# Conformer's second part: weights and rows loaded a stage earlier, second-half loads after the first-half fetches, one batch per tile

**Profile.** One profiled execution on the slowest core, in us unless ns is written; L12 is line 12 of the kernel. 1 busy time (PEld: TensorE's weight loads), 2 busy tenths in 40 slices (PEclk: granted clock), 3 DMA queues, 4 the chain that ended last, 5 costly groups with the idle time before them and its releaser, 6 DMA issues.

```text
span 4394.7 us, 64709 instructions; the slowest of 8 cores (4378.5 to 4394.7 us)
## 1 busy us (share of the span) xinstructions
PE 3599.0 (82%) x19869; PEld 1746.3 (40%) x20021; DVE 2742.4 (62%) x3628; ACT 2073.4 (47%) x3548; POOL 858.8 (20%) x993
## 2 busy tenths in 40 slices
PE   4453398976659997799999999899237799999999
PEld 1101244432246653355555444344013355555444
DVE  3433685255546669788888544254568788888322
ACT  0133633134426657566665444334556666666211
POOL 1000000000030000244444100345112244444000
PEclk9998599958955559899999999899669899999999
DMA  6676412358792216555545355344756434423564
GB/s 74 118 199 174 118 19 43 92 183 282 241 259 64 64 59 184 120 96 94 95 71 101 120 177 166 71 116 127 216 147 188 114 73 78 77 58 80 150 175 142
DMA packets 508586, 551.94 MB, mean 126 GB/s; under 512 B 209968, under 2 KB 440184, under 8 KB 490937
## 3 DMA queue, kind: packets, MB, share of 16 engines
q1 hardware_dynamic: 316106, 471.24, 35.3%
q0 software_dynamic: 192144, 76.56, 15.3%
HBM read 422.37 MB, written 201.91 MB: 142 GB/s over the span
## 4 chain that ended last, share of the span: by engine, by line
PE 51%; DVE 21%; DMA 13%; issue 7%; ACT 3%; SPq 3%; DVEq 1%; POOL 0%; ACTq 0%; POOLq 0%; another core or an unknown queue 0%
PE psall L1842 14%; PE psall L1819 14%; PE psall L2026 5%; DVE f_g L1883 3%; DVE f_u L1883 3%; DMA hbuf<-o_rs_h 3%; DVE f_u L1886 3%; DVE f_g L1886 3%; PE psall L737 3%; DMA hbuf<-c_rs_h 2%; DMA BdK<-f_stg 2%; DVE p_t L679 2%; PE psall L389 2%; PE psall L2038 1%; PE psall L745 1%
## 5 line engine op out<-in xcount | busy, mean ns | idle before, releaser
L1819 PE MATMUL psall<-hnT,f_wg 128*128 128x458 bf16 (+1 forms) x3168 | 679.4, 357 | 18.8 <-DMA f_wu<-ffn_w_up 18.8
L1819 PE MATMUL psall<-hnT,f_wu 128*128 128x458 bf16 (+1 forms) x3168 | 677.8, 357 | 0.0
L1805 POOL TENSOR_TENSOR f_stg<-f_g,f_u 128x456 bf16<-128x456 f32 (+1 forms) x396 | 455.9, 1151 | 705.6 <-DVE f_u L1886 687.9
L1842 PE MATMUL psall<-f_wd,f_a 128*128 128x512 bf16 x2501 | 569.3, 381 | 9.4 <-DVE f_u L1886 6.4
L1819 PEld LDWEIGHTS psall<-hnT,f_wg 128*128 128x128 bf16 x3168 | 306.3, 97 | 325.1 <-issue 27.8
L1819 PEld LDWEIGHTS psall<-hnT,f_wu 128*128 128x128 bf16 x3168 | 308.2, 97 | 304.9 <-issue 2.1
L1861 ACT ACTIVATE f_u<-psall,f_fb,f_fw 128x456 f32<-128x456 f32 (+1 forms) x396 | 288.5, 729 | 238.7 <-PE psall L1819 235.8
L1842 PEld LDWEIGHTS psall<-f_wd,f_a 128*128 128x128 bf16 x2560 | 249.8, 98 | 304.0 <-issue 10.7
L1580 DVE SCALAR_TENSOR_TENSOR f_rs_t<-psall,f_rs_s,f_rs_gg 128x1024 f32<-128x1024 f32 x64 | 82.2, 1284 | 390.8 <-ACT f_rs_s L1548 390.8
L1867 ACT ACTIVATE f_g<-f_g 128x456 f32<-128x456 f32 (+1 forms) x396 | 230.7, 583 | 183.1 <-DVE f_g L1886 151.3
L1861 ACT ACTIVATE f_g<-psall,f_fb,f_fw 128x456 f32<-128x456 f32 (+1 forms) x396 | 286.8, 724 | 57.1 <-PE psall L1819 36.0
(11 more groups left out here) (245 smaller groups left out, 5984.3 us busy)
## 6 DMA issues: line engine op xcount, KB each, us to landing
actT<-f_stg SPq DMA_DIRECT2D x40, 1024.0 KB, 3.9
f_a<-actT SPq DMA_DIRECT2D x32, 1280.0 KB, 8.5
f_rs_h<-hbuf SPq DMA_DIRECT2D x64, 512.0 KB, 4.8
m_w<-w_mod POOLq DMA_DIRECT2D x48, 512.0 KB, 7.7
f_dec<-c_decay SPq DMA_DIRECT2D x16, 1024.0 KB, 10.4
BdK<-f_stg SPq DMA_DIRECT2D x64, 256.0 KB, 2.6
pn_h<-x SPq DMA_DIRECT2D x32, 512.0 KB, 3.2
Bd<-h_stg SPq DMA_DIRECT2D x64, 256.0 KB, 2.7
```

Source lines behind the costliest of these rows:

```text
L1805: pool.tensor_tensor(out=stg[j % 2][:, s:s + n], in0=gu[i % 4][0][:, 0:n], in1=gu[i % 4][1][:, 0:n], op=ALU.mult).then_inc(fu_a.h, 1)
L1819: mm = pe.matmul(ps[m % NB][:, 0:n + 2], wgu[j % 3][half][:, kc, :], hnT[:, kc, s:s + n + 2], start=(kc == 0), stop=(kc == KC - 1))
L1842: mm = pe.matmul(rs.y(i)[:, hf * 512:(hf + 1) * 512], lt, wd[:, j, hf * 512:(hf + 1) * 512], start=(j == 0), stop=(j == NFF - 1))
```

**Timings so far.**

| what | value |
|---|---|
| time, median of 3 runs | 4410.01 us (4408.73 to 4410.45) |
| the profiled execution: time, span of its slowest core | 4396.21 us, 4394.7 us |
| busy share of the span, PE / DVE / ACT / POOL | 82% / 62% / 47% / 20% |
| granted TensorE clock, mean of core 0 | 0.893 |
| the second part, first to last of its chain | about 3109 to 3456 us |
| VectorE, four operations of one tile (L1580, L1584, L1589, L1593) | 1283 + 1265 + 1378 + 1286 ns |
| VectorE, multiply of one batch (L2287), on `hnT` slots | 2406 ns |
| ScalarE, one table load (L2256 and L1545, three each) | 1283 ns |
| store of a residual tile, issue to landing (median) | 5.0 us |
| first scale of a tile in the loop (L1542) | starts at 3206.01 us |

**Computes.**

```python
def conformer_conv(t, w_pw1, b_pw1, w_dw, b_dw, ln_g, ln_b, w_pw2, b_pw2):
    a, g = jnp.split(t @ w_pw1 + b_pw1, 2, axis=-1)
    u = a * jax.nn.sigmoid(g)
    u = dwconv(u, w_dw, b_dw)
    u = jax.nn.silu(layer_norm(u, ln_g, ln_b))      # second part: from here
    return u @ w_pw2 + b_pw2
...
y = conformer_conv(hn, ...)
h = h + gate1 * rms_norm(y, g_mix_post[layer])
hn = rms_norm(h, g_ffn_pre[layer]) * (1 + scale2) + shift2
```

**Modification.**

- `wp2` and two of the three broadcast rows of `Residual` are loaded during stage a, into tiles that live through both stages; the third row is loaded at the start of stage b.
- In the first half a refill of a `u2` slot follows its store for the first three batches; the refills behind batches 5 to 7, which bring second-half data, and the residual rows of tiles 2 and 3 are issued after the last first-half fetch.
- A fetch takes one batch in one transfer, with 256 tokens of each phase, for both halves; the second half's `u3T` lies over the `u2` tiles that stayed in SBUF.
- The eight second-half batches run one behind each of tiles 0 to 7; their fetches are issued two at a time in turns 8 to 11 of the loop.

```diff
+        def load_row(tile, l, row):
+            sp.dma_start(out=tile[:], in_=modrow[l, row:row + 1, :].partition_broadcast(128)[:, 0, :]
+                         ).then_inc(rs_g.h, 16)
...
         def phase_conformer_a: sp_ca
                     for j in range(8):
+                        if j == 2:
+                            load_row(rows[0], 1, 2)
+                            load_row(rows[1], 1, 3)
...
         def phase_conformer_a: pool_ca
+                            if j in (3, 5):
+                                hf = j // 2 - 1
+                                pool.dma_start(out=wp2[:, :, hf * 512:(hf + 1) * 512], in_=wsl(cf_w_pw2, hf * 512, 512)
+                                               ).then_inc(cb_w.h, 16)
...
         def phase_conformer_b
-                u3T = [sb("c2_u3T%d" % i, [128, KC, 8, 128], BF16, st) for i in range(2)]
+                u3T = [sb("c2_u3T", [128, KC, 8, 256], BF16, st)[:],
+                       u2all[:].rearrange("p a g n -> p (a g n)").bitcast(BF16).rearrange("p (k q n) -> p k q n", k=KC, q=8)]
...
-                among = {1: (8, 9, 10, 11), 4: (12, 13, 14, 15)}
+                among = {it: 8 + it for it in range(8)}
...
                     def fetch(k):
-                        c = CF_ORDER[k]
+                        h, c = chunk(k)
                         sp.wait_ge(cb_u3d[k % 2].h, cb_u3d[k % 2].dma(k // 2 + 1))
-                        for qd in range(2):
-                            sp.dma_start(out=u3T[qd][:, c], in_=u3d[0, c * 128:(c + 1) * 128, :, qd * 128:qd * 128 + 128]
-                                         ).then_inc(cb_u3T[qd].h, 16)
+                        sp.dma_start(out=u3T[h][:, c], in_=u3d[h, c * 128:(c + 1) * 128]).then_inc(cb_u3T[h].h, 16)
...
+                    load_row(rs.sh, 1, 4)
                     for k in range(8):
                         store(k)
+                        if k < 3:
+                            refill(k)
                         if k >= 1:
                             fetch(k - 1)
-                        if k == 4:
-                            rs.sp_rows(1, 2)
-                            for i in range(4):
-                                rs.sp_load(i, hbuf)
+                        if k >= 6:
+                            rs.sp_load(k - 6, hbuf)
                     fetch(7)
+                    for k in (5, 6, 7):
+                        refill(k)
+                    for i in (2, 3):
+                        rs.sp_load(i, hbuf)
                     for it in range(32):
-                        if it == 10:
-                            for b in range(2):
-                                sp.wait_ge(cb_u3d[b].h, cb_u3d[b].dma(8))
-                        if it in (10, 15):
-                            qd = 2 if it == 10 else 3
-                            sp.wait_ge(cb_u4.h, cb_u4.at(8 * (qd - 1)))
-                            for kc in range(KC):
-                                sp.dma_start(out=u3T[qd % 2][:, kc], in_=u3d[1, kc * 128:(kc + 1) * 128, :,
-                                                                             (qd - 2) * 128:(qd - 1) * 128]
-                                             ).then_inc(cb_u3T[qd].h, 16)
                         rs.sp_store(it, hbuf)
-                        for k in among.get(it, ()):
-                            store(k)
+                        if it in among:
+                            store(among[it])
+                            refill(among[it])
+                        if 8 <= it < 12:
+                            fetch(2 * it - 8)
+                            fetch(2 * it - 7)
                         if it + 4 < 32:
                             rs.sp_load(it + 4, hbuf)
...
                     for it in range(36):                       # act_cb
                         rs.act_step(it, cb_y, 1)
-                        for k in among.get(it, ()):
-                            silu(k)
+                        if it in among:
+                            silu(among[it])
...
                     for it in range(33):                       # dve_cb
                         rs.dve_step(it)
-                        for k in among.get(it, ()):
-                            norm(k)
+                        if it in among:
+                            norm(among[it])
```

More of the change, by code:

```diff
@@ L1473, in build, with __init__ @@
         nm_ev = Sig(nc, "nm_ev")
+        def load_row(tile, l, row):
+            sp.dma_start(out=tile[:], in_=modrow[l, row:row + 1, :].partition_broadcast(128)[:, 0, :]
+                         ).then_inc(rs_g.h, 16)
         class Residual:
-            def __init__(self, st, tag, norm, rows_in, rows_out, turn, junk=None):
+            def __init__(self, st, tag, norm, rows_in, rows_out, turn, junk=None, rows=None):
                 self.norm, self.rows_in, self.rows_out, self.turn = norm, rows_in, rows_out, turn
-                self.gg = sb(tag + "_gg", [128, D], F32, st)
+                if rows is None:
+                    rows = [sb(tag + "_r%d" % i, [128, D], F32, st) for i in range(1 if norm is None else 3)]
+                self.gg = rows[0]
+                if norm is not None:
+                    self.gs, self.sh = rows[1:]
                 self.hin = [sb(tag + "_h%d" % i, [128, D], F32, st) for i in range(4)]
@@ L1486, in __init__ @@
                 if norm is not None:
-                    self.gs = sb(tag + "_gs", [128, D], F32, st)
-                    self.sh = sb(tag + "_sh", [128, D], F32, st)
                     self.hn = [sb(tag + "_hn%d" % i, [128, D], BF16, st) for i in range(3)]
@@ L1494, in sp_rows @@
             def sp_rows(self, l, row):
-                sp.dma_start(out=self.gg[:], in_=modrow[l, row:row + 1, :].partition_broadcast(128)[:, 0, :]
-                             ).then_inc(rs_g.h, 16)
+                load_row(self.gg, l, row)
                 if self.norm is not None:
                     nl, r0, r1 = self.norm
[L1499 to L1502, removed]
+                    load_row(self.gs, nl, r0)
+                    load_row(self.sh, nl, r1)
             def sp_load(self, i, hsrc):
@@ L1932, in cf_load, with phase_conformer_a @@
                          .rearrange("g p n -> p g n")).then_inc(cb_u2[d % 3].h, 16)
-        def phase_conformer_a(S1, S2, u2s, cb_u2):
+        def phase_conformer_a(S1, S2, u2s, rows, wp2, cb_u2, cb_w):
             ca_c = Sig(nc, "ca_c")
@@ L2099, in phase_conformer_a, with phase_conformer_b @@
                 barrier()
-        def phase_conformer_b(S1, S2, u2s, cb_u2):
+        def phase_conformer_b(S1, S2, u2all, u2s, rows, wp2, cb_u2, cb_w):
             cb_c = Sig(nc, "cb_c")
             cb_bp = Sig(nc, "cb_bp")
-            cb_w = Sig(nc, "cb_w")
             cb_bps = Sig(nc, "cb_bps")
@@ L2114, in phase_conformer_b @@
             cb_u3d = [Sig(nc, "cb_u3d%d" % i) for i in range(2)]
-            cb_u3T = [Sig(nc, "cb_u3T%d" % i) for i in range(4)]
+            cb_u3T = [Sig(nc, "cb_u3T%d" % i) for i in range(2)]
             cb_u4 = Sig(nc, "cb_u4")
@@ L2122, in phase_conformer_b @@
                 ones = sb("c2_one", [65, 128], BF16, st)
-                wp2 = sb("c2_w", [128, KC, D], BF16, st)
                 mean, var, rstd = S1, S2, S2
                 u3 = [sb("c2_u3%d" % i, [128, 8, 256], BF16, st) for i in range(2)]
-                u3T = [sb("c2_u3T%d" % i, [128, KC, 8, 128], BF16, st) for i in range(2)]
+                u3T = [sb("c2_u3T", [128, KC, 8, 256], BF16, st)[:],
+                       u2all[:].rearrange("p a g n -> p (a g n)").bitcast(BF16).rearrange("p (k q n) -> p k q n", k=KC, q=8)]
                 u4 = [sb("c2_u4%d" % i, [128, KC, 128], BF16, st) for i in range(2)]
-                rs = Residual(st, "c2_rs", (1, 3, 4), rows_in_turn, rows_in_turn, turns[:, 1, :])
-                among = {1: (8, 9, 10, 11), 4: (12, 13, 14, 15)}
+                rs = Residual(st, "c2_rs", (1, 3, 4), rows_in_turn, rows_in_turn, turns[:, 1, :],
+                              rows=[*rows, sb("c2_r2", [128, D], F32, st)])
+                among = {it: 8 + it for it in range(8)}
                 qones = rs.hin[3][:, 0:128]
@@ L2151, in store, with refill @@
                                      in_=u3[k % 2][:]).then_inc(cb_u3d[k % 2].h, 16)
+                    def refill(k):
+                        h, c = chunk(k)
                         if c < 6 and 6 * h + c + 3 < 12:
@@ L2193, in pool_cb @@
                 def pool_cb():
-                    for hf in range(2):
-                        pool.dma_start(out=wp2[:, :, hf * 512:(hf + 1) * 512], in_=wsl(cf_w_pw2, hf * 512, 512)
-                                       ).then_inc(cb_w.h, 16)
                     b0, b1, bm = rs.tmp[0][0:1, :], rs.tmp[1][0:1, :], rs.hn[0][0:1, :]
@@ L2214, in gather @@
                     def gather(i):
-                        if i % 8 == 0:
-                            pool.wait_ge(cb_u3T[i // 8].h, cb_u3T[i // 8].dma(8))
+                        if i % 16 == 0:
```

(13 more changed lines are left out.)

**Effect.** Run time stayed within half a per cent, up by 0.22%.

The changed kernel takes 4421.65 us (median of 20 runs) against 4410.23 us of the kernel before (20 runs): ratio 1.0022, 95% interval 1.0014 to 1.003, some 10 us slower. The interval lies clear of no change, but on both sides of the 0.2% that the prediction drew as its line.

The account below looks back on a forecast made before the run. No single engine was taken to bind the some 350 us between last convolution and second feed-forward. 53 us lost, 20 and 18 won made 15 us slower, less a microsecond: 4424 us predicted, range 4410 to 4436.

Parts of the forecast that it names:

- the 0.2% that the prediction drew as its line: Whole time: slower by over 0.2% given chance 0.71, within 0.2% 0.19, faster by over 0.2% 0.10.
- First gather some 20 us earlier: Start of stage b: about 7 MB moved away and whole 4 KB rows fetched, gather at about 3179, 20 us won.
- A turn of about 19.5 us: Residual loop: one batch per tile puts everything in series; eight turns some 152 us, store 8 after 158 against 105.
- the SiLUs: Within each residual-loop turn: eight SiLUs of 587 ns, 4.7 us of the turn.
- Table loads count in full in each turn: Residual-loop turn: scale with its table load 3.1 us and SiLU's table load 1.3, both in series.
- Stores 8 to 27 at 5.45 us each with cheap fetches: Later residual loop: SyncE's store-then-load pace, 19 turns and eight cheap fetches about 109 us against 127, 18 won.
- Stage a has room for the moved loads: Stage a, ahead of the second part: takes in the moved loads, with no time counted for it.
- The sum, 15 us slower: Whole change: 53 us lost in the turns, 20 won at the gather and 18 at later stores.
- a lighter opening: Opening: a microsecond taken off the 15 us slowdown.
- The strongest way to the other side: Gather 28 us earlier, turns 17 us as table loads hide under VectorE: about 4397; faster by over 0.2% given 0.10.

**Why the prediction was right.**

The main cause of the slowdown is the lock between ScalarE and VectorE that one second-half batch per tile makes: within a turn of the tile loop each waits for the other. A turn takes 18.3 us though each engine works about half of it. Below, the loop is the time from the first to the last scale of a tile, the opening that from stage b's first matmul to the first gather, both as means over the cores. Putting the batches back into two runs of four took 49.0 us off the loop; leaving one per tile but moving its SiLU one turn later took 60.1 us off, with the same work done; and one batch per tile alone, in the kernel before, lengthened the loop by 46.8 us. The rest of the change, its loads and fetches, really saves time, some 23 us ahead of the first gather and 13 to 15 in the loop, but less than the batches' order costs.

Point by point:

- *First gather some 20 us earlier, because about 7 MB of loads leave its way and the fetches move whole rows.* Right: the opening went from 87.4 to 64.3 us, 23.1 won. The two causes, fewer loads and longer rows, were not tried apart. The fetches of the second part did become long rows: packets under 512 bytes fell from 35741 (3060 to 3460 us) to 2796 (3060 to 3475 us) on core 0.
- *A turn of about 19.5 us, eight of them putting store 8 some 158 us behind the first scale instead of 105: 53 lost.* The mechanism is right, the size was a little high: 18.3 us a turn, 152.6 us, 47 lost. The terms of the prediction add up to 19.2 us, not 19.5, and eight turns of 19.5 would be 156, not the 152 that it gives. The term that is most off is the SiLUs. Eight times 587 ns are 4.7 us, but from the end of the table load to the next scale it takes 4.05, since SiLU operations start 0.50 us apart and overlap. The Trainium skill, ScalarE: Activation LUTs, section What ACT_TABLE_LOAD costs, gives an overlap of about 93 ns for back-to-back ACTIVATE instructions; this trace shows about 83.
- *Table loads count in full in each turn.* Right, and tested: with Identity in place of these batches' SiLU, and so no table loaded in the turns, a turn took 15.8 us. The same section of that page (the Trainium skill, ScalarE: Activation LUTs) gives 1283 ns for the load and about 1380 ns for a drain with it. The load agrees to the nanosecond; the drain does not show here: 16 loads less shortened the loop by 21.1 us, 1.32 each.
- *Stores 8 to 27 at 5.45 us each with cheap fetches: about 109 us, 18 won.* They took 112.5 us on core 0, 14.8 won. The stores beside the eight fetches came 6.0 to 8.0 us apart, later ones 5.4 to 5.9, so the fetches were not free and the pace was slightly under-counted.
- *Stage a has room for the moved loads.* Wrong. Stage a, the module's first projection and convolution, grew from 317.1 to 321.2 us, and the four kernels with the moved loads have 319.2 to 321.6 where the two without have 317.1. The wait behind it can be read on core 1.

Waits of TensorE in the kernel before, core 1, 2780 to 3118 us (engine line, for whom: us in total, times, longest us):

```profile
PE psall L2038 <- ACT c_u2s L2058: 3.9, 4, 3.1
```

The same wait in the changed kernel:

```profile
PE psall L2049 <- ACT c_u2s L2069: 6.9, 5, 3.1
```

Timeline of the changed kernel, core 1, 2975 to 3036 us, GpSimd and one VectorE sum (start us, us, what):

```profile
2982.89 0.90 POOL L2016 DMA_DIRECT2D c_w<-cf_w_pw  x1
2983.78 18.26 POOL L2020 TENSOR_TENSOR c_band<-c_w,c_mask 128x128 bf16<-128x128 f32 x40
...
3019.31 14.54 POOL L2020 TENSOR_TENSOR c_band<-c_w,c_mask 128x128 bf16<-128x128 f32 x40
3021.94 12.47 DVE L2100 TENSOR_TENSOR cf_S<-cf_S,c_u2s 128x512 f32<-128x512 f32 x1
```

A VectorE sum that takes 0.69 us elsewhere is stretched to 12.47 while GpSimd builds its 40 bands, ScalarE's eviction falls behind, and TensorE waits 3 us for it. On core 1 before the change one sum was stretched so (12.46 us at 2869.98); changed, two were. Of TensorE's wait for that eviction, seven of eight cores show 3.9 us before; changed, six show 6.9 and two about 10, so one or two such meetings came in addition. The six traces together, 48 cores, bear this out: stage a takes 316.0 us on average on the 15 cores with one stretched sum, 320.4 on the 26 with two and 324.3 on the 6 with three, so a second or third meeting costs about 4 us (the one core with none took 317.1). A stretched sum later than 3000 us stands in all 32 cores of the four kernels with the moved loads and in none of the 16 cores of the two without. In stage a these kernels differ in nothing but the moved loads and where their tiles lie in SBUF, so the added meeting comes with the moved loads; by which shift they bring it about is not shown. The Trainium skill, SBUF — State Buffer, section SBUF: two separate sides, says that VectorE and GpSimd share a pair of ports under an exclusive lock, which a VectorE operation with two SBUF inputs takes part in, and that the one that starts first holds it for its whole instruction. The trace fits a lock, but here the sum lost to some thirty GpSimd operations in a row, not to one.

The sum, 15 us slower with one taken off for a lighter opening, compares with 11.3 us in stage b and 4.1 in stage a on the traces, and with about 10 in the time. The prediction's misses nearly cancel: the turns lost 47 us and not 53, and the opening won 23 and not 20, while the later stores won 15 and not 18, and stage a, put at nothing, cost 4. So the signs and the mechanism were read rightly from the trace; that 4424 lies so close to the 4421.65 measured is in part luck.

The strongest way to the other side, turns of 17 us or less because the table loads hide behind VectorE, did not happen. In the trace the load stands behind the wait it might have hidden under.

**What to carry to other kernels.**

When two engines hand work to each other inside one turn of a software pipeline, count the turn as the sum of both, not as the larger: here 18.3 us against 11.1 once the consumer ran one turn behind its producer, with the same instructions. Spreading batches evenly looks smoother but removes the overlap that a run of several batches has within itself; spread only together with a skew of one turn. Here two runs of four took 49.0 us less loop than the even spread, and the even spread with the skew 60.1 us less. And read busy shares against the turn: two engines busy about 50% each on a chain that alternates between them are a lock, not spare room.

**What was not expected of the hardware.**

A two-input VectorE sum of 128x512 f32 was held for 12.47 us, 18 times its length, while GpSimd ran a long row of small two-input operations. These kept the pace they have with no such sum beside them: 40 in 14.5 us, as 80 in 29.0 us at the start of stage a on core 1, where rows with short sums in between take 18.1 to 18.3 us. The meeting is rare, none to three times in the 63 such sums of a core over six traces; it made TensorE wait about 3 us each time.
